# Query products of unsplit fp32 weights, and expert rows gathered from the first query group on

**Profile.** How to read it: one execution, slowest core, us unless ns; L and a number is a source line. 1 busy time by engine, 2 the same in 40 slices (tenths; PEclk the granted TensorE clock), 3 DMA queues, 4 the chain that set the end, 5 groups by cost and what they waited for, 6 DMA issues and landing times. The chain is left out here.

```text
span 2934.2 us, 41834 instructions
## 1 busy us (share of the span) xinstructions
PE 2168.3 (74%) x12888; PEld 1935.5 (66%) x12888; DVE 1985.0 (68%) x3052; ACT 1198.1 (41%) x1924; POOL 2140.9 (73%) x1172
## 2 busy tenths in 40 slices
PE   6997999999999999999979000002330189999996
PEld 5997888888888879999879000002320178878875
DVE  2998333625335134474447999999999889888888
ACT  4344455454454543334333000007980154444443
POOL 3773788889888876677847687787878637777774
PEclk8999999999999999999989555555555599999998
DMA  5552455555555545454533999999999739999997
GB/s 180 176 164 83 162 184 194 190 186 191 187 195 181 190 161 164 150 181 158 172 116 102 362 391 377 363 397 379 396 394 404 272 130 339 329 322 320 317 320 254
DMA packets 231977, 713.76 MB, mean 243 GB/s; under 512 B 17417, under 2 KB 53825, under 8 KB 198721
## 3 DMA queue, kind: packets, MB, share of 16 engines
q1 hardware_dynamic: 168512, 364.08, 36.8%
q0 software_dynamic: 57344, 343.97, 30.5%
q10 hardware_dynamic: 6048, 4.81, 0.5%
HBM read 709.12 MB, written 3.67 MB: 243 GB/s over the span
## 5 line engine op out<-in xcount | busy, mean ns | idle before, releaser
L363 POOL TENSOR_TENSOR w_lo<-raw,w_hi 128x1024 fp32r<-128x1024 f32 x496 | 1206.6, 2450 | 398.9 <-ACT w_hi L776 397.2
L776 ACT CAST w_hi<-raw 128x1024 fp32r<-128x1024 f32 x496 | 516.0, 1050 | 707.5 <-PE bank L441 403.9
L379 POOL DMA_INDIRECT rows<-in_peer_u,ering x256 | 504.7, 1972 | 150.8 <-issue 70.1
L1539 DVE CUSTOM_DVE_ANT_0 rows<-rows,hnat 128x2048 f32<-128x2048 f32 x256 | 575.7, 2291 | 39.2 <-DMA rows<-in_peer_u,ering 27.7
L439 PE MATMUL bank<-B,w_hi 128*128 128x512 f32 x1280 | 449.9, 395 | 17.3 <-DVE B L1170 8.8
L439 PE MATMUL bank<-A,w_hi 128*128 128x512 f32 x1280 | 444.3, 392 | 0.0
L402 POOL DMA_INDIRECT vrows<-in_peer_v,vring x256 | 326.5, 1276 | 146.8 <-POOL vring L396 104.3
L444 PE MATMUL bank<-A,w_hi 128*128 128x256 f32 x1408 | 407.0, 289 | 14.7 <-DVE A L1170 9.1
L445 PE MATMUL bank<-A,w_hi 128*128 128x256 f32 x1408 | 402.8, 286 | 0.0
L446 PE MATMUL bank<-A,w_lo 128*128 128x256 f32 x1408 | 402.6, 286 | 0.0
L710 PE MATMUL misc<-cst,coef 128*128 128x128 f32 x2 | 0.9, 474 | 489.8 <-DVE coef L1565 489.8
(11 more groups left out here) (240 smaller groups left out, 4100.7 us busy)
## 6 DMA issues: line engine op xcount, KB each, us to landing
raw<-in_mlp_w SPq DMA_DIRECT2D x128, 1024.0 KB, 5.1
v_raw<-in_peer_v SPq DMA_DIRECT2D x128, 736.0 KB, 6.3
raw<-in_w_in SPq DMA_DIRECT2D x40, 1024.0 KB, 5.0
raw<-in_cc_w_in SPq DMA_DIRECT2D x64, 512.0 KB, 4.8
raw<-in_cc_w_out SPq DMA_DIRECT2D x16, 1024.0 KB, 5.0
raw<-in_w_out SPq DMA_DIRECT2D x16, 1024.0 KB, 5.1
raw<-in_peer_wq SPq DMA_DIRECT2D x16, 1024.0 KB, 5.1
rows<-in_peer_u,ering POOLq DMA_INDIRECT x256, 9.0
```

The costliest lines, as they stand in the source:

```text
L363: nc.gpsimd.tensor_tensor(w_lo[:, s % 4], raw[:, s // 2, 2 * (s % 2):2 * (s % 2) + 2, :], w_hi[:, s % 4].bitcast(F32), ALU.subtract).then_ ...
L379: pool.indirect_dma_start(rows[:, j, :], None, table, bass.IndirectOffsetOnAxis(ering[:, half, j:j + 1], 0)).then_inc(row_in[j], 16)
L776: nc.scalar.copy(w_hi[:, s % 4], raw[:, s // 2, 2 * (s % 2):2 * (s % 2) + 2, :]).then_inc(hi_done, 1)
L1539: V.tensor_tensor_reduce(out=rows[:, j, :], in0=rows[:, j, :], in1=hnat[:, t, :], scale=1.0, scalar=0.0, op0=ALU.mult, op1=ALU.add, accum_ ...
```

**Starting point.**

- time, median of 3 runs: 2944.73 us (2934.74 to 2948.8)
- profiled execution, its time: 2935.98 us
- its span: 2934.2 us
- PE / DVE / ACT / POOL busy: 2168.3 / 1985.0 / 1198.1 / 2140.9 us
- mean DMA rate over the span: 243 GB/s

**Task.**

```python
def peer_ffn(x, wq, sub_keys, u, v):
    ...
    def chunk(xc):                      # 128 tokens
        qh = (xc @ wq).reshape(PEER_CHUNK, PEER_HEADS, 2, PEER_HALF)
        s1 = jnp.einsum('thd,kd->thk', qh[:, :, 0], sub_keys[0])
        s2 = jnp.einsum('thd,kd->thk', qh[:, :, 1], sub_keys[1])
        v1, i1 = lax.top_k(s1, PEER_TOPK)
        v2, i2 = lax.top_k(s2, PEER_TOPK)
        ...                             # 16 x 16 sums, and the best 16 of them
        best, pos = lax.top_k(cand, PEER_TOPK)
        expert = jnp.take_along_axis(cidx, pos, axis=-1)
        gate = jax.nn.softmax(best, axis=-1)
        act = jax.nn.gelu(jnp.einsum('td,thkd->thk', xc, u[expert]), approximate=False)
        return jnp.einsum('thk,thkd->td', (gate * act), v[expert])
```

**Change tried.** The query groups multiply `raw` (fp32) by X (fp32) directly; nothing is rounded or split for them. The chunks of `raw` are freed by TensorE. The row slots move: four to the place of `w_hi` and `w_lo`, and four to `A_hi` for tile 0 and to `raw` for tile 1. The gathers of tile 0 wait for the end of the mix groups, those of tile 1 for the end of the queries. Dots are written to their place without a ring and a copy, in unrolled rounds, and the selections are made in another order, the first of tile 1 right behind the first of tile 0.

```diff
+CHOSEN = ((0, 0), (1, 0), (0, 1), (0, 2), (0, 3), (1, 1), (1, 2), (1, 3))
...
-        rows = at("rows", o_raw, [P, RING, D])
+        rows_split = at("rows_split", o_hi, [P, RING // 2, D])
+        rows_act = at("rows_act", o_ah, [P, RING // 2, D])
+        rows_raw = at("rows_raw", o_raw, [P, RING // 2, D])
+        def row(t, j):
+            if j < RING // 2:
+                return rows_split[:, j, :]
+            return (rows_raw if t else rows_act)[:, j - RING // 2, :]
...
+            for c in range(4):
+                chunk(c, w_qr, 0, G_QRY)
+            for g in range(1, 4):
+                G = G_QRY + g
+                for c in range(4):
+                    if c < 3:
+                        sp.wait_ge(sub_used, (G - 1) * 7 + (2 * c + 2))
+                    else:
+                        sp.wait_ge(bank_done[3], G)
+                    sp.dma_start(raw[:, c, :, :], w_qr[g, :, 4 * c:4 * c + 4, :]).then_inc(raw_in[c], 16)
...
-            with pool.Fori(0, G_END) as G:
+            with pool.Fori(0, G_QRY) as G:
...
-            pool.wait_ge(bank_done[3], G_END)
             for t in range(NT):
+                pool.wait_ge(bank_done[3], G_END if t else G_QRY)
                 for g in range(4):
-                    pool.wait_ge(eid_ok, 4 * t + g + 1)
+                    pool.wait_ge(eid_ok, CHOSEN.index((t, g)) + 1)
                     gather(a["peer_u"][0], t, t * SLOTS + g * SLOTS // 4, SLOTS // 4)
...
-            groups(A_hi, A_lo, G_QRY, 1, n_op["ln1"], hooks={6: keys_turned})
+            def queries(G, hooks):
+                for s in range(SUBS):
+                    if s in hooks:
+                        hooks[s]()
+                    pe.wait_ge(n_out["ln1"], 2 * s + 2)
+                    pe.wait_ge(raw_in[s // 2], (G + 9) * 16)
+                    for m in range(4):
+                        if s == 0:
+                            pe.wait_ge(bank_free[m], G + 1)
+                        for k in range(2):
+                            kt = 2 * s + k
+                            last = nc.tensor.matmul(bank[m][:, 0:TOK],
+                                                    raw[:, s // 2, 2 * (s % 2) + k, m * P:(m + 1) * P],
+                                                    X[:, kt, :], start=(kt == 0), stop=(kt == KT - 1))
...
+            queries(G_QRY, {6: keys_turned})
             for g in range(1, 4):
-                groups(A_hi, A_lo, G_QRY + g, 1, n_op["ln1"], hooks={2: key_scores(g - 1)})
+                queries(G_QRY + g, {2: key_scores(g - 1)})
...
-            for p in range(4):
-                act.wait_ge(n_out["ln1"], 4 * (p + 1))
-                nc.scalar.copy(A_hi[:, 4 * p:4 * p + 4, :], X[:, 4 * p:4 * p + 4, :]).then_inc(n_hi["ln1"], 1)
...
-                if p:
-                    low_part("ln1", p - 1, X, A_hi, A_lo)
-            low_part("ln1", 3, X, A_hi, A_lo)
...
-                with dve.Fori(first, first + n) as r:
+                for r in range(first, first + n):
                     N = r + t * rounds
                     for j in range(RING):
                         dve.wait_ge(row_in[j], 16 * N + 16)
-                        V.tensor_tensor_reduce(out=rows[:, j, :], in0=rows[:, j, :], in1=hnat[:, t, :], scale=1.0,
-                                               scalar=0.0, op0=ALU.mult, op1=ALU.add, accum_out=dring[:, j:j + 1]
+                        V.tensor_tensor_reduce(out=row(t, j), in0=row(t, j), in1=hnat[:, t, :], scale=1.0,
+                                               scalar=0.0, op0=ALU.mult, op1=ALU.add,
+                                               accum_out=dots[:, t, r * RING + j:r * RING + j + 1]
                                                ).then_inc(row_used, 1)
-                    dve.wait_ge(row_used, N * RING + 2 * RING)
-                    V.tensor_scalar(dots[:, t, bass.ds(r * RING, RING)], dring[:], 1.0, None, ALU.mult
-                                    ).then_inc(dots_ok, 1)
-                    dve.wait_ge(dots_ok, N + 1)
...
+            choose(0, 0)
+            choose(1, 0)
+            expert_dots(0, 0, 1)
+            choose(0, 1)
+            expert_dots(0, 1, 2)
+            choose(0, 2)
+            expert_dots(0, 3, 4)
             choose(0, 3)
             dve.sem_inc(gcen_ok, 1)
-            expert_dots(0, 0, 6)
-            choose(1, 0)
-            expert_dots(0, 6, 6)
+            expert_dots(0, 7, 5)
             choose(1, 1)
             expert_dots(0, 12, 4)
```

**Predicted.** VectorE and the gathers limit each other up to the last dot: VectorE gains 50 less 26 plus 10, so 34 us; gathers 43 less 20, so 23 us. Taking 28 to 31 us gave 2915 us, range 2895 to 2934.

**Effect.** The edit saved 1.3% of the run time.

The changed kernel takes 2901.34 us (median of 4 runs, 2898.62 to 2903.96), the kernel before 2942.19 us (4 runs, one of them new beside the three above). The ratio is 0.9865, with a 95% interval of 0.9842 to 0.9888: faster by 41 us. The profiled execution took 2899.03 us, with a span of 2897.1 us.

The account below looks back on a forecast made before the run.

Parts of the forecast that it names:

- All later work hangs on the last dot: End of the dot stage: what the last dot gains, the whole kernel gains.
- A query group grows from 23 to 28 us: TensorE's query groups: 64 unsplit fp32 products at 0.44 us instead of split ones make a group 28 instead of 23 us.
- The first scores come near 1557 us, 3 us later: First query group: starts some 4 us earlier but runs longer, so first scores near 1557 us, against 1554.37 us.
- The first dot comes 50 us earlier: Start of VectorE's dots: two selections end near 1584 us and the first dot starts there, 50 us earlier.
- Two more selections behind the first dot give 26 us back, at 13 us each: VectorE's dot stage: six selections instead of four lie behind the first dot, costing 26 us; about 13 us each without splits.
- The dropped copies give 10 us: VectorE's dot rounds: dropping the copies gives about 10 us, 5.2 us busy and 8.1 us of waits behind them.
- By VectorE alone the last dot comes 34 us earlier: Dot stage limited by VectorE's own work: the last dot comes 34 us earlier.
- By the gathers, 43 us earlier less 20 us in which the query weights share the transfers, so 23 us: Row gathers: first issue near 1572 instead of 1615.35 us, less some 20 us for 8 MB of query weights: 23 us.
- The rival: Query groups: gathers in flight delay weight chunks, groups slip, selections come late, time near 2962 us; slower was given 0.06.

**Why the prediction was right, and which of its steps missed.**

The forecast was 2915 us, in a range of 2895 to 2934 us; measured were 2901.34 us, 41 us less than before where 28 to 31 us were forecast. The way was right (first dots amid the selections, two more selections behind them). The size came out too low, since both limits that the forecast was taken from were: 34 us by VectorE and 23 us by the gathers, where the last dot came 49 to 54 us earlier. That the time still lies in the range owes something to luck: the range reached 20 us below the forecast, and the medians moved by less than the last dot.

Places given as "after the centring" count from VectorE's first step of the layer norm ahead of the queries. The kernel before was profiled twice, with its last dot 833.6 and 829.1 us after the centring.

The main cause is shown: VectorE makes its first dots while TensorE still works on the queries, instead of standing idle for scores. With the old order of selections alone put back, the early gathers and all else kept, the changed kernel took 2944.0 us, no less than the kernel before (2943.9 us beside it); the new order is the step from there to 2901.3 us, 43 us (ratios to the kernel before 0.9995 and 0.9865). In the old order VectorE waited 50.5 us for scores, 36.8 us of it behind its first selection, while the gathers filled their eight slots and GpSimd stood still for 73.9 us; in the new order it waited 13.7 us. The waits for rows fell from 33.4 to 22.7 us. These 47.5 us are nearly all of the 48.8 us by which the last dot came earlier. The new order needs the early gathers too, though it was not run without them: with the late start (and the old order) the first gather was issued 139.6 us after the centring, and the changed kernel made its first dot at 90.4 us.

In the old order the other parts cancel: unsplit queries alone took 2957.6 us (15 us more than before, by medians; the profile doesn't show where), with unrolled dots 2942.1 us (no difference). The kernel before did not idle for scores as long, but its first two selections were slow:

```profile
DVE val L1477 <- ACT s_sc L1036: 24.1, 3, 19.0
```

Unsplit queries free the selections of the splits (the first two took 44.7 us before, 30.3 us after) and raise the waits for scores from 24.1 to 50.5 us. The new order takes these waits down to 13.7 us. So against the kernel before, VectorE gains 10 us of waits for scores, 14 us of selections, some 26 us of shorter rounds and 5 us of waits for rows, 56 us in sum, where the last dot came 53.7 us earlier (833.6 less 779.9 us). The two parts that together bring nothing in the old order hold 40 of these 56 us.

- "All later work hangs on the last dot": right. From the last dot to the end it was 612.3 us before and 611.1 us after, and 606.8 to 612.1 us in the other profiles.
- "A query group grows from 23 to 28 us": right, 27.8 us for 64 products, 0.434 us each. The Trainium skill, page "FP8 and Floating Point Precision", section "TensorE Precision Notes", says that a true fp32 product makes four passes through the array. Beside the 0.12 us between split products the trace shows 3.6 times, not quite four.
- "The first scores come near 1557 us, 3 us later": missed. Counted from the centring they came 6 us earlier (59.9 against 66.1 us). The first group began 3.7 us earlier, as forecast, and TensorE's products for the scores 1.5 us later (58.2 against 56.7 us). What the forecast left out is ScalarE, which copies the scores. Before, it had roundings of the weights for the next group in front of the copy and began it 8.8 us after the products; now it begins 1.1 us after them (the first two lines are of the kernel before):

```profile
1545.01 1.95 PE L682 MATMUL misc<-subT,qh 128*128 128x128 f32 x16
1553.76 1.07 ACT L1036 COPY s_sc<-misc 128x512 f32<-128x512 f32 x2
```

```profile
1564.32 1.95 PE L701 MATMUL misc<-subT,qh 128*128 128x128 f32 x16
1565.41 0.59 ACT L1073 COPY s_sc<-misc 128x512 f32<-128x512 f32 x1 [7.42 <-PE misc L701]
```

- "The first dot comes 50 us earlier": right in size, 56 us measured (90.4 against 146.5 us after the centring).
- "Two more selections behind the first dot give 26 us back, at 13 us each": a little low. A selection takes 15.15 us without splits beside it, so it is 30 us; the trace of before had such a one already, between 1619.23 us and the first dot at 1634.73 us. That the splits had stretched selections holds: two of their products took 5.55 us beside splits and 1.29 us in the changed kernel, and the three splits beside them took 8.83 us, where one took 2.40 us otherwise. The Trainium skill, page "SBUF — State Buffer", section "SBUF: two separate sides", states that a VectorE instruction with two SBUF inputs and a GpSimd instruction that reads SBUF exclude each other on a shared port pair for a whole instruction; that both sides were stretched agrees with it. The splits of the kernel before:

```profile
1565.66 8.83 POOL L363 TENSOR_TENSOR w_lo<-raw,w_hi 128x1024 fp32r<-128x1024 f32 x3 [0.64 <-ACT w_hi L776]
...
1575.87 2.40 POOL L363 TENSOR_TENSOR w_lo<-raw,w_hi 128x1024 fp32r<-128x1024 f32 x1 [1.38 <-ACT w_hi L776]
```

- "The dropped copies give 10 us": too low as a term of VectorE. A round shrank from 18.6 to 17.7 us, 26 us for 32 of them: the copy and the wait behind it were counted, and the rest of the loop's 0.9 us was not. That the time moved by about 10 us in some kernels (8.5 us with the dots alone changed, 12.4 us on top of everything else) is another thing: there part of the 26 us came back, as waits for rows with the dots alone (27.7 to 33.5 us).
- "By VectorE alone the last dot comes 34 us earlier": the sum of the terms above. With their measured sizes it is 56 less 30 plus 26, so 52 us, and 49 to 54 us were measured (829.1 or 833.6 us after the centring before, 779.9 us after). VectorE was the main limit; it still waited 22.7 us for rows.
- "By the gathers, 43 us earlier less 20 us in which the query weights share the transfers, so 23 us": this step failed, and it had pulled the forecast down. (Its 2.5 us for a row comes from two dots 2.44 us apart.) The first gather came 50.6 us earlier (76.5 against 127.1 us after the centring), and the gathers, first to last, took 692.0 us, with 690.8 and 695.1 us in the two profiles of before, so no 20 us for the weights show in it. What sets the gathers' length is when slots come free: GpSimd waited 6.2 and 15.9 us for dots in just the stretch of the weights, and 82.1 us in all. That the weights went through in these waits is the likely reading; no run changed them by themselves.
- The rival, late weight chunks that delay the selections: its condition came true and had no price. The slowest query chunk landed after 30.9 us, where the median of all weight chunks is 5.0 us, and TensorE waited 8.1 us for chunks; VectorE was busy 49.45 of 50 us in each stretch from 1600 to 1700 us and needed no score sooner. The Trainium skill, page "DMA: Bandwidth & Descriptors", section "Queues, rings and completion order", says that each DMA engine takes turns between its queues, packet by packet; a chunk slowed by gathers in flight agrees with it.
- The stretch from centring to end shrank by 49 us against the second profile of before and by 55 us against the first, the median by 41 us. Part of this is the pace ahead of the change: the changed kernel's profile ran at the slower of two paces (568 records in 100 us), and the kernel before spreads over 22 us (2931.5 to 2953.4 us) with profiles at both. Why the four runs of the changed kernel lie within 6 us of each other, near its profile at the slow pace, stays open.

**What to carry to other kernels.**

When a ring feeds an engine, an earlier start of the loads is worth only what the consumer takes early: with eight slots, gathers that began 63 us sooner moved the last dot by 5 us, about what two profiles of one kernel differ by, and by 54 us once the consumer's work was reordered. Before charging a second stream for shared transfers, look whether the first one has waits for slots in that stretch that can hide it. Parts that cancel can still be what another part needs: unsplit queries and unrolled dots together took the time of the kernel before, and the early gathers and the new order, which stand on the unsplit queries, then took 41 us off. So measure a part where it will stand.

**What the hardware showed unexpectedly.**

- The same stream of split products runs at two paces at granted clock 1.00: 0.3465 us for a pair (512 and 256 columns) in the first profile of before, 0.3522 us in the changed kernel, 1.6% apart. The second profile of before has the slower pace too, by its 568 records in 100 us, and reached the centring 16.5 us later than the first.
- GpSimd's issue of a gather took 0.94 us while VectorE made selections and 1.9 us while it made dots, with the same 128 rows in both.
- A product of two fp32 operands costs 0.434 us for 256 columns, three products of rounded parts 0.36 us: splitting is the faster way on TensorE, and pays for it with work of ScalarE and GpSimd and with the place of the split parts.
